# A two-layer transformer kernel: layer two's feed-forward features as seven block products (Strassen)

**Profiler page.** One profiled execution on the slowest core, in us unless ns is written; L12 is line 12 of the kernel. 1 busy time (PEld: TensorE's weight loads), 2 busy tenths in 40 slices (PEclk: granted clock), 3 DMA queues, 4 the chain that ended last, 5 costly groups with the idle time before them and its releaser, 6 DMA issues.

```text
span 2353.3 us, 32869 instructions
## 1 busy us (share of the span) xinstructions
PE 2282.4 (97%) x12848; PEld 2069.8 (88%) x12848; DVE 1358.8 (58%) x2069; ACT 1015.9 (43%) x1992; POOL 855.5 (36%) x594
## 2 busy tenths in 40 slices
PE   6999999999999989999999999999999999999999
PEld 5888899999999989999999997788878877888887
DVE  6666677799967754654342446668879844111111
ACT  5666666642253242212212237666763354322222
POOL 2666212100034424443343336752220254544443
PEclk9999999999999999999999999999999999999999
DMA  7101111032224424443433331111113232333333
GB/s 271 38 28 37 37 37 40 25 112 77 72 81 156 145 71 131 121 126 112 138 118 119 102 97 55 37 46 46 45 35 110 94 111 91 108 99 99 97 94 96
DMA packets 134809, 208.96 MB, mean 89 GB/s; under 512 B 12544, under 2 KB 66048, under 8 KB 134400
## 3 DMA queue, kind: packets, MB, share of 16 engines
q1 hardware_dynamic: 134656, 206.86, 27.9%
HBM read 202.62 MB, written 4.19 MB: 88 GB/s over the span
## 4 chain that ended last, share of the span: by engine, by line
PE 80%; DVE 11%; ACT 5%; issue 2%; DMA 1%; POOL 1%; SPq 1%; DVEq 0%; ACTq 0%
PE acc L726 21%; PE acc L728 20%; PE acc L727 20%; DVE X L1874 4%; PE sco L927 3%; PE aux L728 3%; PE aux L727 3%; PE aux L726 3%; PE aux L940 3%; ACT M L1199 2%; PE acc L962 1%; DVE M L1740 1%; PE aux L905 1%; DVE WLO L1740 1%; DVE NM L1786 1%
## 5 line engine op out<-in xcount | busy, mean ns | idle before, releaser
L618 POOL TENSOR_TENSOR WLO<-STG,WHI 128x512 fp32r<-128x512 f32 (+2 forms) x500 | 689.7, 1401 | 1390.1 <-ACT WHI L1195 1223.8
L726 PE MATMUL acc<-H,WHI 128*128 128x384 f32 (+2 forms) x1976 | 711.6, 360 | 16.7 <-DVE H L2040 8.6
L728 PE MATMUL acc<-H,WLO 128*128 128x384 f32 (+2 forms) x1976 | 693.7, 351 | 0.0
L727 PE MATMUL acc<-H,WHI 128*128 128x384 f32 (+2 forms) x1976 | 693.5, 351 | 0.0
L1195 ACT ACTIVATE WHI<-STG 128x512 fp32r<-128x512 f32 (+2 forms) x616 | 330.2, 585 | 396.1 <-PE acc L728 357.8
L726 PEld LDWEIGHTS acc<-H,WHI 128*128 128x128 f32 x1976 | 373.1, 189 | 49.7 <-issue 17.5
L727 PEld LDWEIGHTS acc<-H,WHI 128*128 128x128 f32 x1976 | 373.2, 189 | 24.7 <-issue 0.2
L728 PEld LDWEIGHTS acc<-H,WLO 128*128 128x128 f32 x1976 | 372.6, 189 | 25.2
L726 PE MATMUL acc<-RB,WHI 128*128 128x384 f32 (+1 forms) x816 | 288.6, 354 | 3.2 <-DVE RB L1740 1.4
L1740 DVE TENSOR_TENSOR T<-G,acc 128x384 f32<-128x384 f32 (+1 forms) x101 | 60.3, 597 | 394.5 <-PE acc L728 294.6
L728 PE MATMUL acc<-RB,WLO 128*128 128x384 f32 (+1 forms) x816 | 287.6, 352 | 0.0
(11 more groups left out here) (163 smaller groups left out, 2808.6 us busy)
## 6 DMA issues: line engine op xcount, KB each, us to landing
STG<-in_w_fi SPq DMA_DIRECT2D x176, 256.0 KB, 2.7
M<-in_w_mod SPq DMA_DIRECT2D x56, 512.0 KB, 4.6
STG<-in_w_in SPq DMA_DIRECT2D x104, 256.0 KB, 2.7
STG<-in_w_gate SPq DMA_DIRECT2D x96, 256.0 KB, 2.7
STG<-in_w_fo SPq DMA_DIRECT2D x64, 256.0 KB, 2.7
STG<-in_w_br SPq DMA_DIRECT2D x96, 128.0 KB, 2.1
FIRST<-in_w_mod SPq DMA_DIRECT2D x8, 1024.0 KB, 15.7
SOONB<-in_w_mod SPq DMA_DIRECT2D x16, 512.0 KB, 3.7
```

Of the source, the lines that this page charges most:

```text
L618: nc.gpsimd.tensor_tensor(WLO[:, s, a:a + w], STG[:, g, a:a + w], WHI[:, s, a:a + w].bitcast(F32), ALU.subtract).then_inc(S("w_split"), 1)
L726: nc.tensor.matmul(dst, lh, rh, start=first, stop=False)
L727: nc.tensor.matmul(dst, lh, rl, start=False, stop=False)
L728: return nc.tensor.matmul(dst, ll, rh, start=False, stop=last)
```

**Starting point.**

| what | value |
|---|---|
| time before, median of 3 runs | 2357.36 us (2356.73 to 2358.59) |
| profiled execution: span | 2353.3 us |
| profiled execution: mean granted TensorE clock | 0.995 of full speed |
| TensorE matmul busy | 2282.4 us (97%) |
| VectorE busy | 1358.8 us (58%) |
| ScalarE busy | 1015.9 us (43%) |
| GpSimd busy | 855.5 us (36%) |
| DMA, mean rate | 89 GB/s, 27.9% of 16 engines' span |
| chain that ended last: TensorE's share | 80% |

**Computes.**

```python
def swiglu(h, w_in, w_out):
    g, u = jnp.split(h @ w_in, 2, axis=-1)
    return (jax.nn.silu(g) * u) @ w_out
...
        x = x + gt2 * swiglu(modulate(rms_norm(x, g_norm2[l]), sh2, sc2), w_ffn_in[l], w_ffn_out[l])
        if not last:
            xc = xc + cgt2 * swiglu(modulate(rms_norm(xc, g_norm2[l]), csh2, csc2),
                                    w_ffn_in[l], w_ffn_out[l])
    return x
```

**Patch.** In layer two every feature but the first two of the first group (20 of 22) is made in another way. The gate and up weights of one feature, 1024 rows by 2x128 columns, and the normalised input, 1024 by 512 tokens, are seen as 2x2 blocks: two halves of the contraction (4 chunks of 128 each), two output features (gate, up), and two halves of the tokens (256 each). Eight block products of 4 chunks and 256 tokens would give the result; Strassen's algorithm in Winograd's form makes it from seven, with sums of blocks on either side and sums of the products behind. The sums of input blocks (T1 to T4) are made once, before the first such feature, split into high and low parts, and kept. The sums of weight blocks (S1 to S4) are made by VectorE for every feature, from raw weights that land in U or M in turn, 1 MB for a feature. ScalarE makes the seven high parts of 128x512, VectorE two of the low parts and GpSimd the other five. TensorE then makes seven products of 4x3 matmuls of 256 columns, in four PSUM banks of which three are written twice. ScalarE copies two products out and takes silu of one bank, VectorE adds the others and multiplies, and both split the two halves of the new feature. Layer one, the first two features of layer two and the down projections keep their form. Accounting (which half tile waits for which event) is kept by half tiles in place of tiles.

```diff
+OPS = ("A11", "S3", "A12", "S1", "S2", "A22", "S4")
+OPERANDS = ("B11", "T3", "B21", "T1", "T2", "T4", "B22")
+ROLES = "acadbcd"
+VECTOR_LOWS = (0, 1)
+def plain(l, g):
+    return GROUPS[g][1] if l == 0 else 2 if g == 0 else 0
...
+        def pair_store(p, n):
+            return (U if p % 2 == 0 else M)[:, 512 * n:512 * n + 512]
+        RAW_PLACE = {"A11": 0, "A12": 1, "A21": 2, "A22": 3, "S1": 4, "S2": 5, "S3": 2, "S4": 1}
+        ADDED = {"S1": 1, "S3": 2, "S2": 3, "S4": 4}
+        BANK = {"a": sco[0][:, 0:512], "b": sco[0][:, 512:1024], "c": sco[1][:, 0:512], "d": sco[1][:, 512:1024]}
+        def half_tokens(l):
+            return n_tok(l) // 2
...
+            def pair_load(p):
+                l, g, f, _ = pair_list[p]
+                if p - first_pair[l] >= 2:
+                    for i in (1, 6):
+                        sp.wait_ge(*[S(v) if k == 0 else v for k, v in enumerate(low_ready(p - 2, i))])
+                elif p - first_pair[l] == 1:
+                    sp.wait_ge(S("t_ready"), 4)
+                for n in range(4):
+                    src = w_fi[l, 2 * f + n // 2][:, 512 * (n % 2):512 * (n % 2) + 512]
+                    sp.dma_start(pair_store(p, n), src).then_inc(S(f"pair{p % 2}"), 16)
...
+            def pair_split(p):
+                for i, name in enumerate(OPS):
+                    if i in VECTOR_LOWS:
+                        continue
+                    x = pair_list[p][3] + i
+                    pool.wait_ge(S("w_hi"), x + 1)
+                    nc.gpsimd.tensor_tensor(half_slot(WLO, x), pair_store(p, RAW_PLACE[name]), half_slot(WHI, x).bitcast(F32),
+                                            ALU.subtract).then_inc(S("w_split"), 1)
...
-            def product(dst, lh, ll, rh, rl, first, last):
-
-                nc.tensor.matmul(dst, lh, rh, start=first, stop=False)
-                nc.tensor.matmul(dst, lh, rl, start=False, stop=False)
-                return nc.tensor.matmul(dst, ll, rh, start=False, stop=last)
+            def product(dst, lh, ll, rh, rl, first, last, again=False):
+                nc.tensor.matmul(dst, lh, rh, start=first, stop=False, skip_group_check=again)
+                nc.tensor.matmul(dst, lh, rl, start=False, stop=False, skip_group_check=again)
+                return nc.tensor.matmul(dst, ll, rh, start=False, stop=last, skip_group_check=again)
             def wait_half(h):
-                pe.wait_ge(S("w_split"), 2 * c.at("tile") + (h + 1))
+                pe.wait_ge(S("w_split"), made(c.at("tile"), h))
...
+            def feature_pair(p):
+                l, g, f, x = pair_list[p]
+                w = half_tokens(l)
+                for i in range(7):
+                    if i == 0 and p:
+                        pe.wait_ge(S("mix_read"), mix_read(p - 1, "g"))
+                    elif i == 1 and p:
+                        pe.wait_ge(S("mix_made"), mix_made(p - 1, "c21"))
+                    elif i == 2:
+                        pe.wait_ge(S("mix_read"), mix_read(p, "y"))
+                    elif i == 3 and p:
+                        pe.wait_ge(S("mix_made"), mix_made(p - 1, "c12"))
+                    elif i == 4 and p:
+                        pe.wait_ge(S("mix_made"), mix_made(p - 1, "u"))
+                    elif i == 5:
+                        pe.wait_ge(S("mix_read"), mix_read(p, "z"))
+                    elif i == 6:
+                        pe.wait_ge(S("mix_made"), mix_made(p, "v"))
+                    name = OPERANDS[i]
+                    if p == first_pair[l] and name in BLOCK_SUMS:
+                        pe.wait_ge(S("t_ready"), BLOCK_SUMS.index(name) + 1)
+                    low, value = low_ready(p, i)
+                    pe.wait_ge(S(low), value)
+                    hi_, lo_ = half_slot(WHI, x + i), half_slot(WLO, x + i)
+                    first = i in (0, 1, 3, 4)
+                    for k in range(4):
+                        mm = product(BANK[ROLES[i]][:, 0:w], hi_[:, k * P:(k + 1) * P], lo_[:, k * P:(k + 1) * P],
+                                     operand(l, name, 0)[:, k, :], operand(l, name, 1)[:, k, :], first and k == 0, k == 3, not first)
+                    mm.then_inc(S("mix_full"), 1)
+                    half_end.append(("mix_full", 7 * p + i + 1))
...
+            def hi_half():
+                x = split.at("half")
+                t, h = divmod(x, 2)
+                if x >= 2 * SLOTS:
+                    name, value = half_end[x - 2 * SLOTS]
+                    if h == 0 or (name, value) != half_end[x - 2 * SLOTS - 1]:
+                        act.wait_ge(S(name), value)
+                if tile_width[t]:
+                    s, i = t % SLOTS, load_no[t]
+                    a, w = halves(tile_width[t])[h]
+                    act.wait_ge(S(f"w_load{i % STAGES}_{h}"), i // STAGES * 16 + 16)
+                    nc.scalar.activation(WHI[:, s, a:a + w], STG[:, i % STAGES, a:a + w], ACT.Copy).then_inc(S("w_hi"), 1)
+                else:
+                    p, i = pair_halves[x]
+                    name = OPS[i]
+                    if name in ADDED:
+                        act.wait_ge(S("s_add"), 4 * p + ADDED[name])
+                    else:
+                        act.wait_ge(S(f"pair{p % 2}"), 64 * (p // 2 + 1))
+                    nc.scalar.activation(half_slot(WHI, x), pair_store(p, RAW_PLACE[name]), ACT.Copy).then_inc(S("w_hi"), 1)
+                split.step("half")
+            def block_hi(l):
+                for n, name in enumerate(BLOCK_SUMS):
+                    act.wait_ge(S("t_add"), n + 1)
+                    fn(operand(l, name, 0), block_sum(l, name), ACT.Copy, sem="t_hi")
+            def mid_half_hi(p, j):
+                l, g, f, _ = pair_list[p]
+                w = half_tokens(l)
+                act.wait_ge(S("mix_made"), mix_made(p, ("m0", "m1")[j]))
+                fn(BR[:, 0, f - GROUPS[g][0], w * j:w * j + w], mix(l, "AB"[j]), ACT.Copy, sem="mix_high")
+            def second_silu(p):
+                l = pair_list[p][0]
+                act.wait_ge(S("mix_made"), mix_made(p, "c12"))
+                fn(mix(l, "C"), mix(l, "C"), ACT.Silu, sem="mix_silu")
+            def feature_pairs_out(ps):
+                for p in ps:
+                    l, _, _, x = pair_list[p]
+                    w = half_tokens(l)
+                    for i in range(7):
+                        if i == 0 and p > ps[0]:
+                            second_silu(p - 1)
+                        act.wait_ge(S("mix_full"), 7 * p + i + 1)
+                        if i == 0:
+                            if p == first_pair[l]:
+                                act.wait_ge(S("t_ready"), 4)
+                            else:
+                                act.wait_ge(S("mix_made"), mix_made(p - 1, "c12"))
+                            fn(mix(l, "Y"), BANK["a"][:, 0:w], ACT.Copy, sem="mix_read")
+                        elif i == 1:
+                            if p > first_pair[l]:
+                                act.wait_ge(S("mix_made"), mix_made(p - 1, "b"))
+                            fn(mix(l, "Z"), BANK["c"][:, 0:w], ACT.Copy, sem="mix_read")
+                            if p > ps[0]:
+                                mid_half_hi(p - 1, 1)
+                        elif i == 2:
+                            if p > first_pair[l]:
+                                act.wait_ge(S("mix_made"), mix_made(p - 1, "m0"))
+                            fn(mix(l, "G"), BANK["a"][:, 0:w], ACT.Silu, sem="mix_read")
+                        hi_half()
+                    mid_half_hi(p, 0)
+                if ps:
+                    second_silu(ps[-1])
+                    mid_half_hi(ps[-1], 1)

...
+            def weight_sum(p, name):
+                raw_ = lambda v: pair_store(p, RAW_PLACE[v])
+                if name == "S1":
+                    dve.wait_ge(S(f"pair{p % 2}"), 64 * (p // 2 + 1))
+                else:
+                    dve.wait_ge(S("s_add"), c.at("s_add"))
+                if name == "S4":
+                    low, value = low_ready(p, OPS.index("A12"))
+                    dve.wait_ge(S(low), value)
+                a, b, op = {"S1": ("A21", "A22", ALU.add), "S3": ("A11", "A21", ALU.subtract),
+                            "S2": ("A22", "S3", ALU.subtract), "S4": ("A12", "S2", ALU.subtract)}[name]
+                tt(raw_(name), raw_(a), raw_(b), op).then_inc(S("s_add"), 1)
+                c.step("s_add")
+            def weight_low(p, i):
+                x = pair_list[p][3] + i
+                dve.wait_ge(S("w_hi"), x + 1)
+                tt(half_slot(WLO, x), pair_store(p, RAW_PLACE[OPS[i]]), half_slot(WHI, x).bitcast(F32), ALU.subtract).then_inc(S("s_low"), 1)
+            def block_sums(l, *names):
+                for name in names:
+                    a, b = {"T1": ("B12", "B11"), "T3": ("B22", "B12"), "T2": ("B22", "T1"), "T4": ("B21", "T2")}[name]
+                    o, x, y = (block_sum(l, v) for v in (name, a, b))
+                    if name == "T3":
```

(183 more changed lines are left out.)

20 lines of the change are left out of this document (13 added, 7 removed).

**After the run.** Run time went up by 1.2%.

The change made the kernel slower: 2385.72 us (2385.26 to 2391.16) against 2357.98 us of the kernel before, a ratio of 1.0122, 95% interval [1.0108, 1.0137]. The profiled execution spans 2383.5 us where that of before spans 2353.3 us.

What follows compares the result with a forecast made beforehand. TensorE was taken to bound the kernel if other engines keep up: 2357.4 us, less 17 us over 20 features, plus 2 us for the first feature, group ends and input block sums, gives 2342.4 us; range 2338 to 2354.

Steps and rivals of the forecast that it cites:

- The pace of TensorE: Layer two's Strassen features: 84 matmuls take 10.03 us against 10.88 us for a plain feature, saving 17 us in all.
- The step that failed: Beside TensorE in layer two: added VectorE work (7.9 us a feature) and GpSimd work (6.5 us) fit into 10.03 us.
- The start of the first such feature: Start of layer two's Strassen features: allowed 2 us in all, together with group ends and the input's block sums.
- The way to slower that the prediction named: Layer two: VectorE's chain beside GpSimd sets 11.6 us a feature, adding 14 us, 2371 us in all; chance of slower 0.08.

**Why the prediction was wrong.**

The forecast was 2342 us, faster by 0.7%; the kernel took 2385.7 us, slower by 1.2%.

**The pace of TensorE was right.** It was read as 0.12 us for a matmul of 256 columns against 0.227 us for one of 512, so 10.03 us for the 84 matmuls of a Strassen feature against 10.88 us for the 48 of a plain one. Where nothing holds TensorE up, such a feature takes 10.08 us: so it does in two variants of the changed kernel. In both ScalarE converts two half tiles earlier; in one VectorE's second operands lie in PSUM as well, in the other GpSimd's operations are cut to a quarter of their columns. They come to 2347.6 and 2345.7 us. (Neither is a usable kernel: the first puts the contents of a PSUM bank in place of operands, the second leaves out three quarters of GpSimd's low parts.) In time, an eighth fewer columns is worth about a fourteenth (10.88 to 10.08 us).

**The step that failed** is that the work added to VectorE (7.9 us a feature) and to GpSimd (6.5 us) fits beside 10.03 us of TensorE, with about 2 us of slack at each bank. It added up each engine's durations as if the engines were independent, and took them from rows that could not show otherwise: the 0.69 us is that of an operation with a PSUM operand (T<-G,acc), and the 0.42 us comes from a stage (1764 to 1859 us) in which GpSimd did nothing. The runs show two things in its place.

*The main cause is that VectorE and GpSimd shut each other out.* A VectorE operation with both operands in SBUF does not go on while GpSimd's subtraction of two SBUF operands runs: the same 128x512 subtraction took 0.68 us nearly alone and 1.83 us beside GpSimd, while a 128x256 one with an operand in PSUM kept its 0.41 us. TensorE's largest wait, 17.5 us in all, was for a copy by ScalarE; in the period looked at it stood behind a weight sum of VectorE held in this way (1.79 us). Of VectorE's 15 operations a feature 11 are of the first kind. With their second operand taken from PSUM, and nothing else changed, the time fell from 2385.7 to 2364.3 us, by 21.5 us; on top of a longer lead the same edit took off 24.7 us (2372.3 to 2347.6). Shortening GpSimd's operations with VectorE's untouched took off 26.5 us (2372.3 to 2345.7, both with the longer lead) and brought VectorE's own mean for the 256-column ones from 913 to 495 ns. The Trainium skill states this in "SBUF — State Buffer", section "Who interferes with whom": a VectorE instruction with two SBUF inputs contends with a GpSimd instruction that reads SBUF, and the later one blocks until the first ends. The trace agrees: the VectorE operation of 1.83 us ended 0.56 us after GpSimd's.

*The second cause is the lead of ScalarE's conversions.* They ran four half tiles ahead of TensorE, with copies and silus in between that waited for VectorE, so the low part of the sixth product came late (5.8 us of waits in all). Two more half tiles of lead, with nothing else changed, took off 13.5 us; with the exclusion gone as well, 16.7 us (2364.3 to 2347.6). The lead also moves the loads of the raw weights, each of which waits for a low part of the feature two before: with PSUM operands alone VectorE waited for these loads, up to 2.72 us at a time, and with the longer lead too it did not. How the 16.7 us divide between conversions and loads is not shown. The prediction had counted slack at the PSUM banks but not on the path of the weights. The two together account for 38.2 of the 43.3 us between forecast and measurement.

**The start of the first such feature** was allowed 2 us with the group ends. The block sums of the input and their low parts, eight results of 1024 columns by VectorE, stand ahead of the low part that the first product needs: TensorE waits 3.8 us for it in the changed kernel and 4.6 us with PSUM operands and the longer lead together. Behind that wait the clock is low, in the latter kernel 0.50 of full speed (of the two levels, 1.2 GHz), read from the stretches by engine (after the busy times: granted clock, DMA share, GB/s):

```profile
2015.00:2020.00 5.00, 0.55 (x3) 0.12 (x1) 5.00 (x4) 1.34 (x3) 3.64 (x2) 0.87 0.10 27
2020.00:2025.00 5.00, 4.86 (x22) 4.86 (x23) 4.21 (x6) 2.50 (x5) 2.36 (x2) 0.50 0.55 188
```

There the matmuls of 256 columns are 0.213 us apart, 24 of them, which costs 24 x 0.093 = 2.2 us more. That makes about 7 us in place of 2, the 5 us that are still missing. Part of it is the exclusion again, which the PSUM operands did not reach here: VectorE's two low parts just ahead of the first product took 2.35 us together, and 1.54 us where GpSimd's operations were narrow. There the wait was 2.2 us, the clock stayed at 1.00, and by the same sum some 4.5 of that kernel's 26.5 us were gained at this place.

**The way to slower that the prediction named** came near: VectorE's chain, with a semaphore wait at each step and GpSimd working beside it, sets the pace at 11.6 us a feature and 2371 us in all. VectorE's chain it was, but the prediction gave no reason why GpSimd beside it should cost anything; the size was too small (12.02 us) and the chance of 0.08 too low. One view of the kernel before would have raised it. Between 1955 and 1983 us, in VectorE's timeline and GpSimd's, the same operation on SBUF operands (M<-M) stands six times: it takes 1.79 us the five times that it meets GpSimd and 0.68 us the one time that GpSimd is idle. Two of the five:

```profile
1961.17 1.79 DVE L1740 TENSOR_TENSOR M<-M 128x512 f32<-128x512 f32 x1
...
1966.61 1.79 DVE L1740 TENSOR_TENSOR M<-M 128x512 f32<-128x512 f32 x1
```

```profile
1961.11 2.99 POOL L618 TENSOR_TENSOR WLO<-STG,WHI 128x512 fp32r<-128x512 f32 x2 [2.45 <-ACT WHI L1195]
1966.55 2.99 POOL L618 TENSOR_TENSOR WLO<-STG,WHI 128x512 fp32r<-128x512 f32 x2 [2.45 <-ACT WHI L1195]
```

Not tried: the order of the block sums at the start, and an arrangement that keeps the weight sums from meeting GpSimd's operations and still computes the features.

**What to carry to other kernels.**

When work moves from TensorE to VectorE while GpSimd is busy, add the times of VectorE's operations with two SBUF operands and of GpSimd's into one sum and hold that against the stage's period; durations read where one of the two was idle are a lower bound. Operations with an operand in PSUM stay out of that sum. Here the sum, by times from start to start, was 11.8 us a feature, and with enough lead 11.1 us were measured, so it comes out slightly too high. Then follow one weight half from its load to its product, with every instruction that stands ahead of its conversions, because a lead of a few tiles is slack only when nothing that waits for the same stage comes before them.

**What the runs showed of the hardware.**

A held-up VectorE operation ended 0.56 us after GpSimd's, close to its own run of 0.60 us from start to start, while the two GpSimd operations beside it took 2.54 us, 1.27 each: that fits a whole hold and not a sharing of speed. GpSimd is held in turn, but less: its 128x512 subtraction took 1.29 us with VectorE's second operands in PSUM, 1.40 us in the changed kernel and 1.54 us with the longer lead. A quarter of the columns took 0.54 us, with what hold from VectorE is in that.

The clock fell behind some gaps of TensorE and not behind others. A gap of 4.6 us was followed by about 5 us at half the full clock (24 matmuls 0.21 us apart), one of 3.8 us by 16 such matmuls, and with VectorE's operands in PSUM those of 2.37 and 1.78 us by 13 and 17. Gaps of 1.74 and 1.85 us in that same run, of 2.2 us with GpSimd's operations narrow, and those of up to 1.3 us in the features of the changed kernel were followed by none.
